# Long convolutions: GpSimd makes the imaginary half of each spectrum product beside VectorE's real half

## The chip, the cores and the metric

The kernel runs as one program on one core of one Trainium2 chip. The core has TensorE (PE in the views; its weight loads are PEld), VectorE (DVE), ScalarE (ACT), GpSimd (POOL), SyncE (SP) and 16 DMA engines. The metric is the device time of one launch in microseconds (us), the median of the timed runs. All arithmetic here is in float32.

## The reference, cut to what matters

The whole computation is a model of two layers of one kind followed by one layer of another, on 512 tokens of width 1024. In each of the first two layers a part of the token mixer, 256 channels wide, is a pair of long convolutions, one for each order, made with Fourier transforms:

```python
def fft_long_conv(u, k, d):
    l = u.shape[1]
    uf = u.astype(jnp.float32)
    uk = jnp.fft.rfft(uf, n=2 * l, axis=1) * jnp.fft.rfft(k, axis=0)[None]
    y = jnp.fft.irfft(uk, n=2 * l, axis=1)[:, :l]
    return (y + uf * d.astype(jnp.float32)).astype(u.dtype)

def hyena_mixer(h_hy, short_w, short_b, ..., bias_d):
    u = depthwise_conv(h_hy, short_w, short_b)
    v, x1, x2 = jnp.split(u, HY_ORDER + 1, axis=-1)
    k = hyena_filters(h_hy.shape[1], w1, b1, w2, b2, w3, b3, w4, freq)
    z = x1 * fft_long_conv(v, k[:, 0], bias_d[0])
    return x2 * fft_long_conv(z, k[:, 1], bias_d[1])
```

The product in `uk` is a complex one. With a spectrum of the signal (a, b) and one of the filter (c, d), its real half is ac - bd and its imaginary half is ad + bc.

## The kernel before, in words

**Weights.** Every large product is a stream of weight blocks. SyncE loads a block into one of four buffers `w_raw`. GpSimd makes of it a rounded part `w_hi` (L502, one TENSOR_SCALAR over the block) and a rest `w_lo` (L507, four TENSOR_TENSORs, each over a quarter), in two buffers each. TensorE then makes three matmuls for every 128 rows (L538 to L540). GpSimd does this in the order of a list of blocks, `plan`, and nothing else. Since there are two buffers, it makes a block when TensorE has finished the one two places before it. The 14 blocks of the mixer's input product (called w_in here) are followed in the list by the 8 of its output product (called w_out here). TensorE reaches w_out only behind the attention, long after the convolutions.

**The mixer.** For each of the two layers it runs these stages, in this order on VectorE and TensorE: the w_in blocks, and beside them, on VectorE, short convolutions (`hy`, L2110 to L2114) and the taps of another convolution (`y_conv`, L2082); the filters, windowed (`filt`, L2138 to L2143) and summed (L822 on TensorE, one column at a time, of `f_abs`, which ScalarE makes); their spectra (`spec`, L839 on TensorE, L2163 and L2164 on VectorE); the two long convolutions; keys, values and queries of the attention; the attention; w_out.

**One long convolution** (order `o`, 0 or 1, L2199 to L2241). TensorE turns the signal (L870) and transforms it (L882). Then there are two turns (`j`, 0 or 1), each over half of the frequencies. In a turn VectorE adds and subtracts the transforms of the even and odd tokens into `v_pm` (L2210, L2211: each `v_pm[:, s, 0]` is a real, each `v_pm[:, s, 1]` an imaginary part, for the two signs s, 256 channels each). It multiplies all of it with the filter's spectrum into `prod` (L2215, 1024 numbers in each of 128 partitions), multiplies crosswise (L2218, L2219), adds these two (L2220, the imaginary half, in `y_pm[:, :, 1]`), subtracts the two halves of `prod` (L2221, the real half), and makes sum and difference over the sign in `y_spec` (L2222, L2223). TensorE transforms that back (L896), adding the two turns up in the same banks. VectorE then adds the direct term and multiplies with the gate (L2236, L2241, for the two halves of the channels). Between the turns and L2236 of order 0 it also makes a normalisation of `y_conv` (L1738, L1751). Order 1 takes the result of order 0.

**What sets the order.** Every engine has a program of its own, written out by hand, and runs it in order. Engines wait for each other by counting semaphores. `step` lets a VectorE instruction count up `dve_link`; `link` does that and also waits until that instruction has written its result. Two turns in each of two convolutions in each of two layers make eight turns in all.

Of the kernel before, what the change touches and what calls it, by code (L numbers as in the profile page):

```python
# [163 lines left out]
def build(nc, d):  # L164
# [3 lines left out]
    with ctx:  # L168
# [43 lines left out]
        def mid(name, shape, at, dt=F32):  # L212
            return place(name, shape, dt, at)
# [19 lines left out]
        spec = mid("spec", [P, 2, 2, 2, 2, HYC], H_AT)  # L233

        dft = mid("dft", [P, 2, 2, 2, T // 2], H_AT + 24 * K1)
        odds = [mid(f"odds{i}", [P, T], H_AT + (32 + 2 * i) * K1) for i in range(2)]
        decay = mid("decay", [P, TB, T], H_AT + 40 * K1)
        filt = mid("filt", [P, 2, TB, 2, HYC], U_AT)
# [78 lines left out]
        def sem(name):  # L317
            return ctx.enter_context(nc.semaphore(name))
# [50 lines left out]
        consts_in = sem("consts_in")  # L369
        small_in = sem("small_in")  # L370
        tables_in = sem("tables_in")
        out_ready = sem("out_ready")
        pool_tick = sem("pool_tick")
        act_tick = sem("act_tick")
# [108 lines left out]

        @block.gpsimd
        def _(pool):
            n = 0
            for k, first, count in plan:
                def split(j, i=None):
                    m = n + j
                    raw = w_raw[m % RING][:, 0:k * P]  # L490
                    hi = w_hi[m % SPLIT][:, 0:k * P]
                    lo = w_lo[m % SPLIT][:, 0:k * P]

                    pool.wait_ge(w_loaded[m % RING], at_turn(16 * (m // RING + 1), 16, i))
                    if i is not None:
                        pool.sem_inc(pool_tick, 1)
                    if i is not None or m >= SPLIT:

                        pool.wait_ge(gemm_done, at_turn(m - SPLIT + 1, RING, i))
                        if i is not None:  # L500
                            pool.sem_inc(pool_tick, 1)
                    pool.tensor_scalar(hi, raw, 1.0, 1.0, ALU.mult, ALU.mult).then_inc(w_hi_ready, 1)  # L502
                    pool.wait_ge(w_hi_ready, at_turn(m + 1, RING, i))
                    size = k * P // PIECES
                    for q in range(PIECES):
                        part = slice(q * size, q * size + size)
                        ins = pool.tensor_tensor(lo[:, part], raw[:, part], hi[:, part].bitcast(F32), ALU.subtract)  # L507
                    ins.then_inc(w_split, 1)

                if count % RING:  # L510
                    for j in range(count):
                        split(j)
                else:
                    for j in range(RING):
                        split(j)
                    with pool.Fori(1, count // RING) as i:
                        for j in range(RING):
                            split(j, i)
                n += count
# [1182 lines left out]
        def _(dve):  # L1702
# [9 lines left out]
            def link(ins):  # L1712

                dve.wait_ge(dve_link, step(ins))
# [335 lines left out]
            def mixer(layer):  # L2050
# [148 lines left out]
                for o in range(2):  # L2199
                    w.aux += TB  # L2200
                    w.m += TB
                    for j in range(2):
                        a, m_odd = w.small()
                        a, m = w.small()
                        wait_taken(dve, m_odd)
                        small_done(a)
                        even, odd = (v.rearrange("p (h c) -> p h c", h=2) for v in (ring[m % 4][:, :], odds[j][:, :]))
                        if j:
                            dve.wait_ge(vec_ready, w.vec)
                        step(dve.tensor_tensor(v_pm[:, 0, :, :], even, odd, ALU.add))  # L2210
                        dve.tensor_tensor(v_pm[:, 1, :, :], even, odd, ALU.subtract).then_inc(taken[m % 4], 1)  # L2211
                        dve.wait_ge(dve_link, links[0])
                        wait_taken(dve, m)
                        k_ = spec[:, o, j, :, :, :]
                        step(dve.tensor_tensor(prod[:, :, :, :].rearrange("p s h c -> p s (h c)"),  # L2215
                                               v_pm[:, :, :, :].rearrange("p s h c -> p s (h c)"),
                                               k_.rearrange("p s h c -> p s (h c)"), ALU.mult))
                        step(dve.tensor_tensor(y_pm[:, :, 1, :], v_pm[:, :, 0, :], k_[:, :, 1, :], ALU.mult))  # L2218
                        link(dve.tensor_tensor(y_pm[:, :, 0, :], v_pm[:, :, 1, :], k_[:, :, 0, :], ALU.mult))  # L2219
                        link(dve.tensor_tensor(y_pm[:, :, 1, :], y_pm[:, :, 1, :], y_pm[:, :, 0, :], ALU.add))  # L2220
                        link(dve.tensor_tensor(y_pm[:, :, 0, :], prod[:, :, 0, :], prod[:, :, 1, :], ALU.subtract))  # L2221
                        step(dve.tensor_tensor(y_spec[:, j, 0, :, :], y_pm[:, 0, :, :], y_pm[:, 1, :, :], ALU.add))  # L2222
                        arrived(dve.tensor_tensor(y_spec[:, j, 1, :, :], y_pm[:, 0, :, :], y_pm[:, 1, :, :],  # L2223
                                                  ALU.subtract))
# [411 lines left out]
```

## Time and profile before

| | |
|---|---|
| Time, median of 3 runs | 3338.73 us (3336.09 to 3341.49) |
| The profiled execution: its own time | 3338.94 us |
| The profiled execution: its span | 3337.1 us |
| PE busy | 3119.1 us (93%) |
| DVE busy | 1599.8 us (48%) |
| POOL busy | 1882.9 us (56%) |
| Turns of the long convolutions | 4 between 569.8 and 612.8 us, 4 between 1689.6 and 1732.6 us |

The span is the time from the first to the last recorded instruction. The busy shares are means over stages that differ: in a stage of large products TensorE has hardly a gap, while in the convolutions it waits, and GpSimd has nothing to do. What a change in the convolutions is worth is read there, from who waits for whom, not from the shares.

### The profile page before, as it was taken

The numbers are of one execution on the slowest core, as the hardware profiler recorded it, in microseconds if no ns is written. First come the engines' busy times: TensorE is split into PE (matmuls) and PEld (weight loads), VectorE is DVE, ScalarE is ACT, GpSimd is POOL, SyncE is SP. The second block draws the span as 40 slices with busy tenths as digits, with TensorE's granted clock in tenths as the row PEclk, the third lists the DMA queues.
The fourth block names the chain that finished last, engine by engine and source line by source line (L and its number), as shares of the span: only waits on it lengthen the run. The fifth ranks groups of instructions, "written<-read, shape, count | busy, mean of one in ns | idle before, by whom it ended". The sixth has DMA issues, their size and how long they took to land.

```text
span 3337.1 us, 39172 instructions
## 1 busy us (share of the span) xinstructions
PE 3119.1 (93%) x14168; PEld 2404.4 (72%) x14168; DVE 1599.8 (48%) x2395; ACT 706.9 (21%) x1393; POOL 1882.9 (56%) x2079
## 2 busy tenths in 40 slices
PE   6999887899999999998889899997999999999998
PEld 5888664467888788886555688885777666677786
DVE  4313487764313521226867421226664688753414
ACT  2101112351101110011125210013432444420101
POOL 5867670016867777776200577774673332277866
PEclk9999997899999999999789999998999999999999
DMA  3323230002323233233100133232332111123322
GB/s 120 110 81 105 71 108 32 7 14 86 112 79 102 82 100 101 88 101 100 59 7 1 57 100 102 88 101 76 116 97 89 51 40 44 33 82 101 102 81 76
DMA packets 70225, 258.97 MB, mean 78 GB/s; under 512 B 7518, under 2 KB 10782, under 8 KB 69568
## 3 DMA queue, kind: packets, MB, share of 16 engines
q1 hardware_dynamic: 61344, 238.86, 22.3%
q10 hardware_dynamic: 8736, 18.17, 1.8%
q8 instruction: 91, 1.49, 0.2%
q14 instruction: 54, 0.44, 0.0%
HBM read 254.90 MB, written 2.10 MB: 77 GB/s over the span
## 4 chain that ended last, share of the span: by engine, by line
PE 42%; DVE 6%; ACT 1%; issue 1%; POOL 0%; DVEq 0%; ACTq 0%; POOLq 0%
PE psum L538 10%; PE psum L539 10%; PE psum L540 10%; PE psum L691 1%; PE psum L707 1%; PE psum L615 1%; PE psum L769 1%; PE psum L711 1%; PE psum L709 1%; DVE mx L1998 1%; DVE prob L2045 1%; PE psum L738 1%; DVE rinv L1738 1%; PE psum L641 0%; PE psum L978 0%
## 5 line engine op out<-in xcount | busy, mean ns | idle before, releaser
L507 POOL TENSOR_TENSOR w_lo<-w_raw,w_hi 128x256 fp32r<-128x256 f32 (+2 forms) x1660 | 1412.3, 881 | 34.6
L502 POOL TENSOR_SCALAR w_hi<-w_raw 128x1024 fp32r<-128x1024 f32 (+2 forms) x415 | 470.8, 1134 | 1397.3 <-PE psum L540 1185.5
L538 PE MATMUL psum<-u_hi,w_hi 128*128 128x512 f32 x2400 | 957.1, 399 | 40.7 <-DVE u_lo L1755 31.3
L539 PE MATMUL psum<-u_lo,w_hi 128*128 128x512 f32 x2400 | 944.2, 393 | 0.0
L540 PE MATMUL psum<-u_hi,w_lo 128*128 128x512 f32 x2400 | 943.2, 393 | 0.0
L538 PEld LDWEIGHTS psum<-u_hi,w_hi 128*128 128x128 f32 x2400 | 456.6, 190 | 169.7 <-issue 52.7
L540 PEld LDWEIGHTS psum<-u_hi,w_lo 128*128 128x128 f32 x2400 | 456.7, 190 | 97.4
L539 PEld LDWEIGHTS psum<-u_lo,w_hi 128*128 128x128 f32 x2400 | 457.4, 191 | 94.7 <-issue 3.0
L538 PE MATMUL psum<-h_hi,w_hi 128*128 128x512 f32 x960 | 374.0, 390 | 4.1 <-issue 4.1
L539 PE MATMUL psum<-h_lo,w_hi 128*128 128x512 f32 x960 | 373.5, 389 | 0.0
L540 PE MATMUL psum<-h_hi,w_lo 128*128 128x512 f32 x960 | 373.5, 389 | 0.0
L1861 DVE TENSOR_TENSOR htmp<-psum,rinv 128x512 f32<-128x512 f32 x88 | 60.9, 692 | 414.9 <-PE psum L540 414.9
L538 PEld LDWEIGHTS psum<-h_hi,w_hi 128*128 128x128 f32 x960 | 180.2, 188 | 44.3 <-issue 6.8
L540 PEld LDWEIGHTS psum<-h_hi,w_lo 128*128 128x128 f32 x960 | 180.2, 188 | 37.6
L539 PEld LDWEIGHTS psum<-h_lo,w_hi 128*128 128x128 f32 x960 | 180.2, 188 | 36.8
L1237 ACT ACTIVATE h_hi<-htmp 128x512 f32 (+1 forms) x120 | 75.9, 633 | 614.6 <-DVE htmp L1866 529.8
L1843 DVE SCALAR_TENSOR_TENSOR x<-psum,x 128x512 f32<-128x512 f32 x48 | 33.2, 692 | 337.8 <-PE psum L540 337.8
L1225 ACT ACTIVATE sg<-full 128x512 f32<-128x512 f32 x88 | 55.6, 632 | 579.0 <-DVE full L1858 579.0
L1880 DVE TENSOR_TENSOR h_lo<-htmp,h_hi 128x512 f32 (+1 forms) x120 | 113.7, 948 | 113.7 <-ACT h_hi L1237 113.7
L1794 DVE SCALAR_TENSOR_TENSOR x<-psum,x 128x512 f32<-128x512 f32 x64 | 44.3, 692 | 256.0 <-PE psum L540 256.0
L1858 DVE TENSOR_TENSOR full<-psum,rinv 128x512 f32<-128x512 f32 x88 | 60.9, 692 | 170.4 <-PE psum L540 170.3
L1187 ACT ACTIVATE sq<-x 128x512 f32<-128x512 f32 x72 | 45.4, 631 | 343.3 <-DVE x L1794 333.7
(305 smaller groups left out, 3401.9 us busy)
## 6 DMA issues: line engine op xcount, KB each, us to landing
w_raw<-in_w SPq DMA_DIRECT2D x335, 512.0 KB, 3.5
w_raw<-in_w SPq DMA_DIRECT2D x48, 768.0 KB, 4.1
w_raw<-in_w SPq DMA_DIRECT2D x32, 640.0 KB, 3.9
w_c<-in_w_c ACTq DMA_DIRECT2D x2, 2048.0 KB
x<-in_xt SPq DMA_DIRECT2D x1, 2048.0 KB, 8.4
decay<-in_decay ACTq DMA_DIRECT2D x4, 512.0 KB, 8.0
dft<-in_dft ACTq DMA_DIRECT2D x8, 256.0 KB, 10.9
idft<-in_idft ACTq DMA_DIRECT2D x2, 1024.0 KB, 5.9
```

The lines of the kernel that those rows point to most:

```text
L502: pool.tensor_scalar(hi, raw, 1.0, 1.0, ALU.mult, ALU.mult).then_inc(w_hi_ready, 1)
L507: ins = pool.tensor_tensor(lo[:, part], raw[:, part], hi[:, part].bitcast(F32), ALU.subtract)
L538: pe.matmul(out, hi[:, c, :], rhs_hi(c), start=(s == 0), stop=False)
L539: pe.matmul(out, hi[:, c, :], rhs_lo(c), start=False, stop=False)
L540: mm = pe.matmul(out, lo[:, c, :], rhs_hi(c), start=False, stop=(s == k - 1))
L1187: act.activation(sq[w.sq % 2][:, :], x[:, c, :], ACT.Square).then_inc(sq_ready, 1)
L1225: act.activation(sg[c % 2][:, :], full[c % 2][:, :], ACT.Silu).then_inc(gate_ready, 1)
L1237: act.activation(dst, htmp[c % 2][:, :], ACT.Copy).then_inc(h_hi_ready, 1)
L1794: dve.scalar_tensor_tensor(tile, ring[m % 4][:, :], scale, tile, ALU.mult, ALU.add).then_inc(taken[m % 4], 1)
L1858: dve.tensor_tensor(full[c % 2][:, :], ring[gate % 4][:, :], rinv[:, :], ALU.mult).then_inc(taken[gate % 4], 1)
L1861: dve.tensor_tensor(hid, ring[up % 4][:, :], rinv[:, :], ALU.mult).then_inc(taken[up % 4], 1)
L1880: dve.tensor_tensor(dst, htmp[c % 2][:, :], high.bitcast(F32), ALU.subtract).then_inc(h_ready, 1)
```

## The change

Of each turn's complex product VectorE keeps the real half: `prod` and the subtraction. GpSimd makes the imaginary half, with three instructions of 512 numbers per partition: a product into `y_pm[:, :, 1]`, a product into a new tile `imag`, and their sum into `y_pm[:, :, 1]`. It may start when VectorE has written `v_pm` (`pm_ready`, counted up by VectorE), waits for its own two products (`imag_made`), and reports the sum (`imag_ready`), for which VectorE waits before the first addition into `y_spec`.

GpSimd does the turns of a layer at one place of its program: behind the last w_in block and ahead of the first w_out block. The first two w_out blocks were made there while the last w_in blocks were being multiplied; they now follow all four turns of the layer.

```diff
+        imag = mid("imag", [P, 2, HYC], H_AT + 36 * K1)
...
         @block.gpsimd
         def _(pool):
-            n = 0
+            def imaginary(layer):
+
+                for o in range(2):
+                    for j in range(2):
+                        turn = 4 * layer + 2 * o + j + 1
+                        k_ = spec[:, o, j, :, :, :]
+                        pool.wait_ge(pm_ready, turn)
+                        pool.tensor_tensor(y_pm[:, :, 1, :], v_pm[:, :, 0, :], k_[:, :, 1, :], ALU.mult)
+                        pool.tensor_tensor(imag[:, :, :], v_pm[:, :, 1, :], k_[:, :, 0, :], ALU.mult)\
+                            .then_inc(imag_made, 1)
+                        pool.wait_ge(imag_made, turn)
+                        pool.tensor_tensor(y_pm[:, :, 1, :], y_pm[:, :, 1, :], imag[:, :, :], ALU.add)\
+                            .then_inc(imag_ready, 1)
+
+            n, layer = 0, 0
             for k, first, count in plan:
+                if count == 8 and k == 8 and layer < DEPTH:
+                    imaginary(layer)
+                    layer += 1
+
                 def split(j, i=None):
...
                         dve.wait_ge(dve_link, links[0])
                         wait_taken(dve, m)
+                        dve.sem_inc(pm_ready, 1)
                         k_ = spec[:, o, j, :, :, :]
-                        step(dve.tensor_tensor(prod[:, :, :, :].rearrange("p s h c -> p s (h c)"),
+                        link(dve.tensor_tensor(prod[:, :, :, :].rearrange("p s h c -> p s (h c)"),
                                                v_pm[:, :, :, :].rearrange("p s h c -> p s (h c)"),
                                                k_.rearrange("p s h c -> p s (h c)"), ALU.mult))
-                        step(dve.tensor_tensor(y_pm[:, :, 1, :], v_pm[:, :, 0, :], k_[:, :, 1, :], ALU.mult))
-                        link(dve.tensor_tensor(y_pm[:, :, 0, :], v_pm[:, :, 1, :], k_[:, :, 0, :], ALU.mult))
-                        link(dve.tensor_tensor(y_pm[:, :, 1, :], y_pm[:, :, 1, :], y_pm[:, :, 0, :], ALU.add))
                         link(dve.tensor_tensor(y_pm[:, :, 0, :], prod[:, :, 0, :], prod[:, :, 1, :], ALU.subtract))
+                        dve.wait_ge(imag_ready, 4 * layer + 2 * o + j + 1)
                         step(dve.tensor_tensor(y_spec[:, j, 0, :, :], y_pm[:, 0, :, :], y_pm[:, 1, :, :], ALU.add))
```

On VectorE, one turn (order 0, j = 0 of the first layer) stood like this before; the waits in brackets are for semaphores.

```order
L2211 TENSOR_TENSOR v_pm<-psum,odds_107 128x512
L2215 TENSOR_TENSOR prod<-v_pm,spec 128x1024 [waits taken1,dve_link]
L2218 TENSOR_TENSOR y_pm<-v_pm,spec 128x2x256
L2219 TENSOR_TENSOR y_pm<-v_pm,spec 128x2x256
L2220 TENSOR_TENSOR y_pm<-y_pm 128x2x256 [waits dve_link]
L2221 TENSOR_TENSOR y_pm<-prod 128x2x256 [waits dve_link]
L2222 TENSOR_TENSOR y_spec<-y_pm 128x512 [waits dve_link]
```

The same turn on VectorE in the changed kernel, whose line numbers differ:

```order
L2233 TENSOR_TENSOR v_pm<-psum,odds_108 128x512
L2238 TENSOR_TENSOR prod<-v_pm,spec 128x1024 [waits dve_link,taken1]
L2241 TENSOR_TENSOR y_pm<-prod 128x2x256 [waits dve_link]
L2243 TENSOR_TENSOR y_spec<-y_pm 128x512 [waits imag_ready,dve_link]
L2244 TENSOR_TENSOR y_spec<-y_pm 128x512
```

Three instructions are gone, and the subtraction and the first addition each wait for the one before. On GpSimd, the place between the last w_in block (L502 and L507 on `w_raw_53`) and the first w_out block (on `w_raw_54`) read like this before:

```order
L502 TENSOR_SCALAR w_hi_57<-w_raw_53 128x1024 [waits gemm_done,w_loaded1]
L507 TENSOR_TENSOR w_lo_59<-w_raw_53,w_hi_57 128x256 [waits w_hi_ready]
L507 TENSOR_TENSOR w_lo_59<-w_raw_53,w_hi_57 128x256 x3
L502 TENSOR_SCALAR w_hi_56<-w_raw_54 128x1024 [waits gemm_done,w_loaded2]
L507 TENSOR_TENSOR w_lo_58<-w_raw_54,w_hi_56 128x256 [waits w_hi_ready]
```

The same place on GpSimd in the changed kernel; the three rows of a turn stand there four times, once here:

```order
L529 TENSOR_TENSOR w_lo_59<-w_raw_53,w_hi_57 128x256 x3
L497 TENSOR_TENSOR y_pm<-v_pm,spec 128x2x256 [waits pm_ready]
L498 TENSOR_TENSOR imag<-v_pm,spec 128x512
L501 TENSOR_TENSOR y_pm<-y_pm,imag 128x2x256 [waits imag_made]
L524 TENSOR_SCALAR w_hi_56<-w_raw_54 128x1024 [waits gemm_done,w_loaded2]
```

The four turns stand ahead of all w_out blocks, and the first w_out block waits behind them. No instruction of TensorE, ScalarE or SyncE is moved.

## Rows read from the trace of the kernel before

**Rows 1.** The page's busy times by engine.

```profile
PE 3119.1 (93%) x14168; PEld 2404.4 (72%) x14168; DVE 1599.8 (48%) x2395; ACT 706.9 (21%) x1393; POOL 1882.9 (56%) x2079
```

**Rows 2.** Chain of waits, second layer's convolutions: start, us, engine, tile, line.

```profile
1690.99 1.23 DVE prod L2215
...
1694.91 0.69 DVE y_spec L2222
...
1696.33 0.69 DVE v_pm L2210
```

**Rows 3.** Timeline of DVE, first turn: start us, us, engine, line, operation, out<-in.

```profile
571.17 1.23 DVE L2215 TENSOR_TENSOR prod<-v_pm,spec 128x1024 f32<-128x1024 f32 x1
572.31 0.68 DVE L2218 TENSOR_TENSOR y_pm<-v_pm,spec 128x512 f32<-128x512 f32 x1
...
574.36 0.69 DVE L2221 TENSOR_TENSOR y_pm<-prod 128x512 f32<-128x512 f32 x1
575.09 0.69 DVE L2222 TENSOR_TENSOR y_spec<-y_pm 128x512 f32<-128x512 f32 x1
```

**Rows 4.** Timeline of PE: matmuls back from the spectra, both layers.

```profile
583.17 3.89 PE L896 MATMUL psum<-idft,y_spec 128*128 128x256 f32 x16 [2.78 <-DVE y_spec L2223]
...
1702.99 5.49 PE L896 MATMUL psum<-idft,y_spec 128*128 128x256 f32 x16 [2.78 <-DVE y_spec L2223]
```

**Rows 5.** Timeline of POOL: L507 undisturbed, by size, and L502 ahead of one.

```profile
47.88 1.05 POOL L502 TENSOR_SCALAR w_hi<-w_raw 128x1024 fp32r<-128x1024 f32 x1 [0.76 <-PE psum L540]
49.02 2.83 POOL L507 TENSOR_TENSOR w_lo<-w_raw,w_hi 128x256 fp32r<-128x256 f32 x4
...
158.23 3.92 POOL L507 TENSOR_TENSOR w_lo<-w_raw,w_hi 128x384 fp32r<-128x384 f32 x4
...
332.66 3.38 POOL L507 TENSOR_TENSOR w_lo<-w_raw,w_hi 128x320 fp32r<-128x320 f32 x4
```

**Rows 6.** Timelines of DVE (L2082) and POOL (L507): side by side, then DVE alone.

```profile
433.12 7.26 DVE L2082 SCALAR_TENSOR_TENSOR y_conv<-conv_pad,cols,y_conv 128x512 f32<-128x512 f32 x6
...
435.35 4.49 POOL L507 TENSOR_TENSOR w_lo<-w_raw,w_hi 128x256 fp32r<-128x256 f32 x4
...
508.00 2.86 DVE L2082 SCALAR_TENSOR_TENSOR y_conv<-conv_pad,cols,y_conv 128x512 f32<-128x512 f32 x4
```

**Rows 7.** Timeline of POOL: first w_out block, and the third.

```profile
493.79 1.10 POOL L502 TENSOR_SCALAR w_hi<-w_raw 128x1024 fp32r<-128x1024 f32 x1 [1.03 <-PE psum L540]
494.97 3.73 POOL L507 TENSOR_TENSOR w_lo<-w_raw,w_hi 128x256 fp32r<-128x256 f32 x4
...
736.40 1.06 POOL L502 TENSOR_SCALAR w_hi<-w_raw 128x1024 fp32r<-128x1024 f32 x1 [231.82 <-PE psum L540]
```

**Rows 8.** Timeline of DVE: L2082 beside those two blocks, both layers; then the filters.

```profile
496.19 3.73 DVE L2082 SCALAR_TENSOR_TENSOR y_conv<-conv_pad,cols,y_conv 128x512 f32<-128x512 f32 x4
...
502.13 3.66 DVE L2082 SCALAR_TENSOR_TENSOR y_conv<-conv_pad,cols,y_conv 128x512 f32<-128x512 f32 x4
...
1608.66 3.92 DVE L2082 SCALAR_TENSOR_TENSOR y_conv<-conv_pad,cols,y_conv 128x512 f32<-128x512 f32 x4
...
1614.79 4.39 DVE L2082 SCALAR_TENSOR_TENSOR y_conv<-conv_pad,cols,y_conv 128x512 f32<-128x512 f32 x4
```

**Rows 9.** Timeline of PE: what waits for the filters of the first layer.

```profile
519.60 13.81 PE L822 MATMUL psum<-ones,f_abs 128*128 128x1 f32 x64 [0.27 <-DVE filt L2138]
```

**Rows 10.** The instructions of L1861, which reads a bank and one tile: min/median/max ns.

```profile
L1861 DVE TENSOR_TENSOR htmp<-psum,rinv x88: 691/692/693, 42.3 to 2208.2; 128x512 f32<-128x512 f32 x88
```

**Rows 11.** Timeline of DVE behind the first layer's last turn.

```profile
615.04 0.75 DVE L2236 SCALAR_TENSOR_TENSOR prod<-hy,mx,psum 128x512 f32<-128x512 f32 x1 [2.27 <-PE psum L896]
615.82 0.75 DVE L2241 SCALAR_TENSOR_TENSOR hy<-prod,nb,hy 128x512 f32<-128x512 f32 x1
616.75 0.75 DVE L2236 SCALAR_TENSOR_TENSOR prod<-hy,mx,psum 128x512 f32<-128x512 f32 x1 [0.18 <-PE psum L896]
```

**Rows 12.** Window of the second layer: us, busy PE, PEld, DVE, ACT, POOL, PEclk, DMA.

```profile
1703.00:1710.00 7.00, 5.47 (x16) 4.05 (x16) 6.89 (x7) 0.00 (x0) 0.00 (x0) 0.76 0.00 0
```

More of the change, by code:

```diff
@@ L371, in build @@
         tables_in = sem("tables_in")
+        pm_ready = sem("pm_ready")
+        imag_made = sem("imag_made")
+        imag_ready = sem("imag_ready")
         out_ready = sem("out_ready")
```

## The prediction

> **What bounds the kernel now.** I read the page's busy times first. PE is busy for 93% of the span, DVE for 48% and POOL for 56% [rows 1]. That speaks against any worth of freeing VectorE, but it is a mean. So next I read the chain of waits in the convolutions of the second layer. There the chain runs through VectorE, one instruction after the other: `prod`, the products, the sum, both additions into `y_spec`, and then at once `v_pm` of the next turn [rows 2]. All four turns of the layer stand in it like this. The timeline of PE says the same from the other side: the matmuls L896 wait 2.78 us for `y_spec` [rows 4]. So a microsecond more or less in a turn is one more or less in the span, and there are eight turns. The timeline of DVE gives the turn: from the start of L2215 to that of L2222 it is 575.09 - 571.17 = 3.92 us [rows 3]. The other turns are alike.
>
> **VectorE's share of a turn.** L2218, L2219 and L2220 go. L2215 takes 1.23 us and now has to be waited for, about 1.27 us to the next start, and L2221 takes 0.73 us from start to start [rows 3]. VectorE could begin L2222 after 2.0 us. Were GpSimd's half free, that would save 1.92 us a turn and 15.4 us in all.
>
> **GpSimd's share.** The trace has no POOL instruction of 512 numbers, but three smaller sizes of the same operation, four at a time: 2.83 us for 256, 3.38 us for 320, 3.92 us for 384 [rows 5]. One is 0.71, 0.85 and 0.98 us, so 64 numbers more cost 0.136 us, and 512 should cost 0.98 + 2 x 0.136 = 1.25 us. A wait of POOL for its own result costs 0.09 us (1.05 us from 47.88, next start at 49.02) [rows 5]. I take 0.1 us for each of the two hand-overs between the engines. A turn is then 0.1 + 3 x 1.25 + 0.09 + 0.1 = 4.04 us, against 3.92 us. Even alone, GpSimd is not faster than the three instructions that it relieves and the subtraction behind them: +0.12 us a turn, +1.0 us for eight.
>
> The Trainium skill, page GPSIMD Engine Reference, section Engine selection, speaks against the change: it gives elementwise work to VectorE and calls GpSimd about 2x slower for two inputs. By that, one instruction would be an estimated 2 x 0.69 = 1.38 us, and a turn 0.4 us longer than by my line through three sizes, 3.1 us in all. No row here has that size on POOL, so the sum goes by the line.
>
> **The two beside each other.** For the first half of its work GpSimd runs beside VectorE's `prod` and subtraction, and both read two SBUF tiles. The nearest rows are L2082 beside L507. Four L2082 alone take 2.86 us, 0.715 each; beside L507 six take 7.26 us, 1.21 each, which is 1.69 times as long, and L507 takes 4.49 instead of 2.83 us, 1.59 times [rows 5, 6]. In milder places it is 3.73 against 2.86 us for L2082 (1.30 times) and 3.73 against 2.83 us for L507 (1.32 times) [rows 7, 8]. Heavy: VectorE's 2.0 us become 3.4 us, in which POOL loses 3.4 x (1 - 1/1.59) = 1.26 us, so a turn is 5.30 us, +1.38. Mild: 2.6 us, POOL loses 0.63 us, a turn is 4.67 us, +0.75. In both VectorE is done first and the turn ends with GpSimd. I take +1.3 us, near the heavy end: in the mild rows the engines had other instructions between, here both start at the same moment and read without pause. Eight turns: **+10.4 us**, with the ends +1.0 (no disturbance at all) and +18.6 us (POOL disturbed through all three, 3.75 x 1.59 + 0.29 = 6.25 us a turn), of which 6 to 11 us are likely. Queued behind VectorE's new wait are L2222, L2223 and the next `v_pm`, and for these TensorE waits; nothing else on VectorE could fill the time.
>
> **The two w_out blocks, ahead.** They were made early, beside the last w_in blocks [rows 7], and beside VectorE's taps. VectorE has no gap there, up to the filters, for which TensorE waits and then runs L822 for 13.81 us [rows 9]. So that stretch is on the path. In the first layer the two groups of four L2082 take 3.73 and 3.66 us, against 2.86 alone: 0.87 + 0.80 = 1.67 us [rows 6, 8]. In the second they take 3.92 and 4.39 us: 1.06 + 1.53 us, of which the first is partly due to the last w_in block, which stays; I take 2.3 us. With the blocks gone from there: **-4.0 us**, ends -4.3 and 0 (if TensorE or ScalarE take over as the bound).
>
> **The two w_out blocks, behind.** They now start right after the layer's last imaginary half. TensorE needs them only behind the attention: the third one was made at 736.40, the moment the first had been used, after 231.82 us without work [rows 7]. So that they are made some 120 us later (from 493.79 to behind the last turn) costs nothing, nor do SyncE's loads behind them. But for about 8 us they run beside L2222, L2223 and both pairs of L2236 and L2241. An instruction that reads a bank and one tile isn't disturbed: L1861 takes 691 to 693 ns in all of 88 cases, all of them in stages where POOL works [rows 10]. So L2236 costs nothing. L2222 and L2223 run beside a POOL instruction with one input: 0.15 us each. The two L2241 [rows 11]: 0.2 and 0.4 us. That is 0.9 us a layer, **+1.8 us**, ends 0 and +4.0 (four times 0.5 us, the heavy ratio, in two layers).
>
> The Trainium skill, page GPSIMD Engine Reference, section Key points, says that GpSimd shares its SBUF interfaces with VectorE, with contention where a DVE instruction has two SBUF inputs. By that rule, which rows 6 and 10 bear out, the price stands; without it the sum would be +1.0 us of the turns and nothing of either move.
>
> **Sum.** 10.4 - 4.0 + 1.8 = +8.2 us on the profiled execution's own time of 3338.94 us (span 3337.1 us and 1.8 us around it), so 3347.1 us. The median of the runs shown is 3338.73 us, 0.2 us away, which I leave out.
>
> **Rivals.**
> - *Mild disturbance, no measurable change.* +0.75 us a turn is +6.0, with -4.0 for the front and +1.0 behind: +3.0 us, 3342 us. For it: rows 8 show the mild case with the same instructions. Against it: the first two POOL products fall wholly beside VectorE.
> - *GpSimd keeps VectorE's pace; faster.* If its instruction took the 0.69 us of VectorE's, a turn would be 2.4 us, -1.5 x 8 = -12.2, and with -4.0 and +1.8 it ends at 3324.5 us. This decides once a POOL instruction takes less than (3.92 - 0.29) / 3 = 1.21 us, disturbance included. Against it: 384 numbers already take 0.98 us undisturbed [rows 5].
> - *The front gains nothing.* If the filters' stage is held by TensorE's 13.81 us in another way than by its start [rows 9], the -4.0 is missing: 3351 us. Against it: L822 starts on a VectorE instruction.
> - *TensorE's clock.* The same 16 matmuls L896 take 3.89 us in one layer and 5.49 us in the other, where the granted clock was 0.76 over the window, between the 1.2 and 2.4 GHz levels [rows 4, 12]. With longer waits ahead of them, four such groups more at the lower level would add 4 x 1.6 = 6.4 us: 3353.5 us. Against it: both waits were 2.78 us, so the wait alone doesn't set the level.
>
> **Chances.** The forecast 0.48, mild disturbance 0.30, clock 0.10, no gain in front 0.07, GpSimd keeping pace 0.05. The range is 3340 to 3353 us: it holds the mild case and most of the two slow ones. What a measurement of this kernel can tell from no change is about 0.2%, 6.7 us. The forecast lies just beyond it, and about a quarter of its chance lies within. So slower is 0.36 + 0.10 + 0.07 and a little for mild cases at their upper end, 0.55; same 0.40; faster 0.05.
>
> **What would show it.** In the changed profile each turn, from `prod` to the first `y_spec`, should take 4.7 to 5.3 us, VectorE idle for 1 to 2 us of it and released by POOL's addition; POOL's products should take 1.6 to 2.0 us and its addition, beside an idle VectorE, 1.25 us; `prod` should take nearly 2 us. The L2082 groups behind the last w_in block should take 2.86 us, and the filters start 1.7 and 2.3 us earlier. POOL should make two w_out blocks right after the fourth turn. The prediction is wrong if a turn takes under 4.4 us, if POOL's addition differs from 1.25 us, or if the time from the first turn's start to the attention grows by something other than the turns.

## The result, and the profile after

| | median us | range, runs |
|---|---|---|
| before | 3339.69 | 3336.09 to 3341.49, 10 |
| changed | 3346.67 | 3344.22 to 3351.88, 10 |

The ratio of the runs is 1.0025, with a 95% interval of 1.0015 to 1.0035: slower by 7.0 us. The prediction was +8.2 us, 3347.1 us, in a range of 3340 to 3353. The profiled execution of the changed kernel is one of its long ones: its own time was 3351.69 us, its span 3349.9 us, 12.8 us more than the span before. So this profile is read for single durations, and sums are checked against the medians.

The chain of waits in the second layer's order 0, in the changed kernel (start us, us, engine, tile, line), answers to [rows 2]:

```profile
1696.21 0.61 DVE v_pm L2233
1696.82 0.04 DVEq L2236
1696.87 0.07 issue
1696.93 1.27 POOL y_pm L497
1698.20 2.21 POOL imag L498
1700.41 0.07 issue
1700.48 1.60 POOL y_pm L501
1702.08 0.03 issue
1702.11 0.02 DVEq L2242
1702.13 0.05 issue
1702.18 0.69 DVE y_spec L2243
```

Before, the chain ran through VectorE alone. Now it leaves VectorE after `v_pm`, runs through GpSimd's three instructions, and comes back for `y_spec`. The three take 1.27 + 2.21 + 1.60 = 5.08 us of it, the hand-overs 0.11 us out and 0.10 us back, the wait inside 0.07 us. VectorE's side of the first turn, on its timeline, answers to [rows 3]:

```profile
570.93 2.34 DVE L2238 TENSOR_TENSOR prod<-v_pm,spec 128x1024 f32<-128x1024 f32 x1
573.30 1.64 DVE L2241 TENSOR_TENSOR y_pm<-prod 128x512 f32<-128x512 f32 x1
576.17 0.69 DVE L2243 TENSOR_TENSOR y_spec<-y_pm 128x512 f32<-128x512 f32 x1 [1.23 <-POOL y_pm L501]
```

GpSimd's side of the same turn:

```profile
570.92 1.27 POOL L497 TENSOR_TENSOR y_pm<-v_pm,spec 128x512 f32<-128x512 f32 x1 [79.35 <-DVEq L2236]
572.15 2.24 POOL L498 TENSOR_TENSOR imag<-v_pm,spec 128x512 f32<-128x512 f32 x1
574.48 1.59 POOL L501 TENSOR_TENSOR y_pm<-y_pm,imag 128x512 f32<-128x512 f32 x1
```

From `prod` to the first `y_spec` it is 576.17 - 570.93 = 5.24 us, against 3.92 us before; the eight turns take 5.23 to 5.25 us. `prod` went from 1.23 to 2.34 us and the subtraction from 0.69 to 1.64 us, and still VectorE waits 1.23 us.

The ends of these five instructions (start plus duration) follow one another: GpSimd 572.19, VectorE 573.27, GpSimd 574.39, VectorE 574.94, GpSimd 576.07 us. Each ends 0.55 to 1.13 us behind the one before, which is 0.14 to 0.15 us less than it takes undisturbed (1.27 us for GpSimd's, 1.23 and 0.69 us for VectorE's). So the two engines take turns by whole instructions, and the one that started first is not slowed. Here that is GpSimd's first product, 0.01 us ahead of `prod`, and 0.01 to 0.02 us ahead in all eight turns. This reading is worked out from the rows; no run changed who starts first.

The stretches of the two kernels, from the starts and ends of named VectorE instructions in the two profiles (first layer / second layer; a plus is time lost):

| stretch | difference, us |
|---|---|
| start of w_in to the first `filt` | -1.78 / -2.35 |
| first `filt` to the first `v_pm` | +1.16 / -1.37 |
| both turns of order 0 | +2.73 / +2.73 |
| gate of order 0 and TensorE's transforms to the next `v_pm` | +0.16 / +0.71 |
| both turns of order 1, up to the end of the last `y_spec` | +4.00 / +3.98 |
| from there to the end of the last gate | +2.70 / +2.65 |
| the attention's preparation | 0.00 / +0.01 |

These rows add up to 15.3 us, more than the span's 12.8 us. Some 2.9 us are given back in the third layer, which the change doesn't touch; other differences outside the rows are under 1 us. TensorE's timeline there, before and after; the granted clock over these matmuls was 0.50 and 1.00:

```profile
2904.51 3.68 PE L769 MATMUL psum<-pt,v 128*64 128x128 f32 x32 [0.69 <-ACT pt L1324]
```

```profile
2919.77 1.97 PE L791 MATMUL psum<-pt,v 128*64 128x128 f32 x32 [0.69 <-ACT pt L1346]
```

These 32 matmuls make 1.7 us of it, and their neighbours, also at a higher clock, the rest. The second profiles of both kernels (e10 and e7 below) show 3.68 and 1.97 us again. Why the clock differs there was not tested.

Two turns cost 2.73 us. Order 1 costs 1.27 us more, all of it in its last two instructions, which ran beside the first w_out block. On the timeline of VectorE behind the first layer's last turn, answering to [rows 11]:

```profile
616.81 1.44 DVE L2243 TENSOR_TENSOR y_spec<-y_pm 128x512 f32<-128x512 f32 x1 [1.24 <-POOL y_pm L501]
618.18 1.21 DVE L2244 TENSOR_TENSOR y_spec<-y_pm 128x512 f32<-128x512 f32 x1
623.35 0.75 DVE L2257 SCALAR_TENSOR_TENSOR prod<-hy,mx,psum 128x512 f32<-128x512 f32 x1 [3.97 <-PE psum L918]
624.14 0.93 DVE L2262 SCALAR_TENSOR_TENSOR hy<-prod,nb,hy 128x512 f32<-128x512 f32 x1
```

GpSimd beside them:

```profile
616.68 1.04 POOL L524 TENSOR_SCALAR w_hi<-w_raw 128x1024 fp32r<-128x1024 f32 x1
617.80 3.53 POOL L529 TENSOR_TENSOR w_lo<-w_raw,w_hi 128x256 fp32r<-128x256 f32 x4
```

L2243 took 1.44 instead of 0.69 us, beside a GpSimd instruction with a single input, which had started 0.13 us earlier and was not slowed itself. L2257, which reads a bank, took 0.75 us as ever, and the gate L2262 0.93 us.

### The profile page after: what moved, and what is told of

It reads as the page before. It is cut to its first block, busy times and chain, and to the rows that moved or that the text cites. A ratio compares the mean times of both kernels' runs of the same rounds, so it can differ in the third digit from the quotient of the medians.

```text
span 3349.9 us, 39180 instructions
## 1 busy us (share of the span) xinstructions
PE 3123.0 (93%) x14168; PEld 2409.0 (72%) x14168; DVE 1599.3 (48%) x2371; ACT 706.9 (21%) x1393; POOL 1919.7 (57%) x2103
## 4 chain that ended last, share of the span: by engine, by line
PE 42%; DVE 5%; ACT 1%; POOL 1%; issue 1%; DVEq 0%; ACTq 0%; POOLq 0%
PE psum L560 10%; PE psum L561 10%; PE psum L562 10%; PE psum L713 1%; PE psum L729 1%; PE psum L637 1%; PE psum L791 1%; PE psum L733 1%; PE psum L731 1%; PE psum L760 1%; DVE mx L2020 1%; DVE prob L2067 1%; PE psum L663 0%; PE psum L1000 0%; PE psum L650 0%
## 5 line engine op out<-in xcount | busy, mean ns | idle before, releaser
L497 POOL TENSOR_TENSOR y_pm<-v_pm,spec 128x512 f32<-128x512 f32 x8 | 10.1, 1267 | 208.4 <-DVEq L2236 208.4
```

## The experiments

All runs below were timed beside the kernel before, whose median was 3339.86, 3340.03 and 3340.27 us in the three groups.

**e1: the two w_out blocks first.** The changed kernel with its turns behind the two blocks:

```diff
-                if count == 8 and k == 8 and layer < DEPTH:
-                    imaginary(layer)
-                    layer += 1
+                turns = count == 8 and k == 8 and layer < DEPTH
...
                     for j in range(RING):
+                        if turns and j == SPLIT:
+                            imaginary(layer)
+                            layer += 1
                         split(j)
```

> The changed kernel, but GpSimd makes the first two w_out blocks before the four turns of a layer, where they were made before the change. Theory (the turns are what costs): each turn still takes 5.24 us from prod to the first y_spec against 3.92 before, 8 x 1.32 = +10.6 us, the L2082 groups beside the two blocks are slow again (3.7 us and more), so nothing is won in front and nothing lost behind: about 3350 us, 3 us slower than the changed kernel. Rival (where the two blocks are made is what costs, since the profile of the changed kernel shows some 4 us a layer lost behind the last turn): the time falls back to within 2 us of the kernel before.

Measured: 3351.63 us, ratio 1.0038 (1.0025 to 1.0051), 5.0 us above the changed kernel where 3 were expected. Turns 5.23 to 5.25 us, the front within 0.2 us of before, order 1 at +2.71 us, as much as order 0. With the blocks in their old place the turns cost 11.8 us by the medians and 10.9 us in the profile. The rival fell.

**e2: the blocks between the orders.** The call of `imaginary` split in two, one order ahead of the two blocks and one behind:

```diff
                     for j in range(RING):
+                        if turns and j == 0:
+                            imaginary(layer, 0)
+                        if turns and j == SPLIT:
+                            imaginary(layer, 1)
+                            layer += 1
                         split(j)
```

> The changed kernel, but GpSimd makes the first two w_out blocks between the turns of order 0 and those of order 1, where VectorE waits some 9 us for TensorE. Theory: turns +10.6 us, front -4.0 us, nothing behind: 3346 us. If the blocks behind the last turn really cost the changed kernel 4 us a layer in most executions, this kernel is 8 us faster than the changed one and level with the one before (3339 us); if the profile overstates them, it is less than 3 us faster than the changed one.

Measured: 3348.24 us, ratio 1.0024 (1.0015 to 1.0033), above both expectations, and not told apart from the changed kernel (its interval is 1.0015 to 1.0035). The place was not what I had meant. GpSimd began the blocks right after order 0's last sum, not in VectorE's idle time. On VectorE's timeline:

```profile
585.37 1.44 DVE L2246 TENSOR_TENSOR y_spec<-y_pm 128x512 f32<-128x512 f32 x1 [1.23 <-POOL y_pm L501]
586.73 1.20 DVE L2247 TENSOR_TENSOR y_spec<-y_pm 128x512 f32<-128x512 f32 x1
587.86 3.34 DVE L1763 RECIPROCAL rinv<-std 128x512 f32<-128x512 f32 x1
591.23 2.17 DVE L1776 SCALAR_TENSOR_TENSOR y_conv<-y_conv,cols,rinv 128x512 f32<-128x512 f32 x2
```

The additions and L1776 (1.42 us for two before) are slowed, and so is the first gate (L2265, 1.13 us); the reciprocal is not. That is 1.27 + 1.12 us a layer, in a stretch that has no gap, so this run does not test the idle place; e8 does.

**e3 and e4: the kernel before, only the two blocks moved.** GpSimd waits for a semaphore before the first w_out block. In e3 VectorE counts it up after the gate of order 0, in e4 after the last turn's subtraction; the diff is e3's:

```diff
+                if count == 8 and k == 8 and layer < DEPTH:
+                    layer += 1
+                    pool.wait_ge(blocks_may, layer)
...
+                    if o == 0:
+                        dve.sem_inc(blocks_may, 1)
```

> The kernel before with all products on VectorE; only the first two w_out blocks are made later, when VectorE has finished order 0 and waits for TensorE. Theory: the L2082 groups take 2.86 us each, the front is 4.0 us shorter over the two layers, turns stay at 3.92 us, nothing is lost elsewhere: 3335.7 us, faster than both kernels. Rival (the front is not on the path, or TensorE's clock gives it back): no change from before, 3339.7 us.

> The kernel before with all products on VectorE; the first two w_out blocks are made from the subtraction of the last turn on, so in the place where the changed kernel makes them. Front -4.0 us as in the run with the blocks in VectorE's idle time. Behind: by the prediction's price +1.8 us, so 3337.5 us; by the profile of the changed kernel (both additions into y_spec 1.3 us longer together, and some 2.7 us more until the gate) 4 us a layer, +8 us, so 3343.7 us. The difference to the run with the blocks in the idle time is the price of the place.

Measured: e3 3333.96 us, ratio 0.9979 (0.9970 to 0.9988), faster than both kernels; e4 3340.45 us, 1.0003 (0.9994 to 1.0011). In e3 the groups of four L2082 are no longer slowed, which answers to [rows 8]:

```profile
496.33 2.85 DVE L2087 SCALAR_TENSOR_TENSOR y_conv<-conv_pad,cols,y_conv 128x512 f32<-128x512 f32 x4
...
501.39 2.85 DVE L2087 SCALAR_TENSOR_TENSOR y_conv<-conv_pad,cols,y_conv 128x512 f32<-128x512 f32 x4
```

Moving the blocks won 5.9 us by the medians. In e3's profile the front itself is 1.78 and 1.40 us shorter in the two layers; another 1.69 us is gone in the stretch behind it in the first layer, a size that e10 below also shows with nothing changed. The bad place behind costs 3340.45 - 3333.96 = 6.5 us by the medians, between e4's two expectations. Its profile shows 2.2 us a layer of it, in the two additions (1.57 and 1.21 us) and both gates (1.29 and 1.13 us); the rest is not explained, and e4's runs spread from 3336.84 to 3353.56 us.

**e5: one after the other.** VectorE's wait for `imag_ready` ahead of `prod` instead of behind the subtraction:

```diff
                         dve.sem_inc(pm_ready, 1)
+                        dve.wait_ge(imag_ready, 4 * layer + 2 * o + j + 1)
...
-                        dve.wait_ge(imag_ready, 4 * layer + 2 * o + j + 1)
```

> The changed kernel, but VectorE waits for GpSimd's imaginary half before it starts prod, so that the two never run beside each other in a turn. Theory (GpSimd's own length and the mutual disturbance make the turn): GpSimd's three instructions take 1.25 to 1.27 us each, prod 1.23 and the subtraction 0.69 us as before the change, and a turn from prod's old place to the first y_spec is 4.0 + 2.0 = 6.0 us, only 0.8 us more than side by side (5.24). So of the 2.0 us of VectorE's work that lie beside GpSimd's 0.8 are hidden and 1.2 lost to disturbance. Rival (the hand-overs between the engines are what costs, not the disturbance): GpSimd's second product still takes 2.2 us here.

Measured: one execution, 3360.58 us. GpSimd's timeline, one turn:

```profile
568.83 1.28 POOL L497 TENSOR_TENSOR y_pm<-v_pm,spec 128x512 f32<-128x512 f32 x1 [78.19 <-DVEq L2236]
570.07 1.28 POOL L498 TENSOR_TENSOR imag<-v_pm,spec 128x512 f32<-128x512 f32 x1
571.42 1.26 POOL L501 TENSOR_TENSOR y_pm<-y_pm,imag 128x512 f32<-128x512 f32 x1
```

So the 1.25 us worked out from three smaller sizes was right, and the hand-overs are small: the rival fell. Two turns of order 0 are 3.96 us longer than before, 1.98 each, against 1.37 side by side. Of VectorE's 2.0 us only 0.6 are hidden by running beside GpSimd.

**e6: one product on GpSimd.** It makes `imag` alone; VectorE makes the other product and the sum:

```diff
-                        pool.tensor_tensor(y_pm[:, :, 1, :], v_pm[:, :, 0, :], k_[:, :, 1, :], ALU.mult)
...
-                        pool.tensor_tensor(y_pm[:, :, 1, :], y_pm[:, :, 1, :], imag[:, :, :], ALU.add)\
...
+                        link(dve.tensor_tensor(y_pm[:, :, 1, :], v_pm[:, :, 0, :], k_[:, :, 1, :], ALU.mult))
...
                         dve.wait_ge(imag_ready, 4 * layer + 2 * o + j + 1)
+                        link(dve.tensor_tensor(y_pm[:, :, 1, :], y_pm[:, :, 1, :], imag[:, :, :], ALU.add))
```

> GpSimd makes only one of the two crosswise products; VectorE makes prod, the other product, the subtraction and the sum. Theory: GpSimd's product is ready in time, VectorE waits for nothing, but its prod is slowed while GpSimd works: the undisturbed sum is 3.3 us, the disturbance some 1.0 us, so a turn is 4.2 to 4.4 us, still over 3.92, +3 us over eight turns; with the front shortened and the two blocks behind the last turn as in the changed kernel about 3339 to 3340 us, between the kernels. Rival (the disturbance only shifts time while GpSimd is late anyway): the turn is 3.3 us, -5 us over eight turns, about 3331 us.

Measured: 3344.40 us, 1.0015 (1.0006 to 1.0024). The turn is 4.30 us, within the 4.2 to 4.4 us expected. VectorE and GpSimd in one turn:

```profile
571.44 2.34 DVE L2234 TENSOR_TENSOR prod<-v_pm,spec 128x1024 f32<-128x1024 f32 x1
573.70 0.68 DVE L2237 TENSOR_TENSOR y_pm<-v_pm,spec 128x512 f32<-128x512 f32 x1
```

```profile
571.42 1.28 POOL L497 TENSOR_TENSOR imag<-v_pm,spec 128x512 f32<-128x512 f32 x1 [79.64 <-DVEq L2232]
```

`prod` is 1.11 us longer beside one GpSimd product of 1.28 us, which saved VectorE one instruction of 0.6 us. The rival, a turn of 3.3 us, fell. The time came out 4 to 5 us above the expectation. The fourth turn of each layer took 6.07 us: with its product done so early, GpSimd began the w_out blocks beside the rest of that turn. I had not counted that. The first TENSOR_SCALAR of these blocks, which started while `prod` was running, took 2.02 us instead of 1.04.

**e7: the changed kernel again.**

> The changed kernel once more, for a second profile beside more times. Theory (the 2.7 us that the first profile lost in each layer between the last turn and the gate are TensorE's matmuls at the lower clock, which not every execution has): turns again 5.24 us and both additions into y_spec of the last turn again 1.3 us longer, but the stretch from there to the gate 0 to 1.6 us longer in at least one layer; time 3346 to 3347 us. Rival (it is the two blocks on GpSimd beside it): the stretch is again 2.7 us longer in both layers.

Measured: 3345.86 us, ratio 1.0019 (1.0010 to 1.0028). Turns 5.23 to 5.25 us; the stretch from the last `y_spec` to the gate +1.60 us in both layers, at the upper end of what I had written, against +2.70 and +2.65 in the first profile. The same 16 matmuls on TensorE's timeline, in the first profile and in this one:

```profile
619.44 6.60 PE L918 MATMUL psum<-idft,y_spec 128*128 128x256 f32 x16 [3.15 <-DVE y_spec L2244]
```

```profile
618.69 5.49 PE L918 MATMUL psum<-idft,y_spec 128*128 128x256 f32 x16 [3.91 <-DVE y_spec L2244]
```

The mean granted clock over a window around each was 0.55 and 0.72. In the kernel before they took 3.89 us in the second layer (1732.62 us in its chain of waits), and over the same place in the first layer the clock was 1.00. So these matmuls make up the stretch: 5.49 - 3.89 = 1.60 and 6.60 - 3.89 = 2.71 us.

The step from 5.49 to 6.60 us differs from one execution to the next. The step from 3.89 to 5.49 us does not look like chance. With slow turns this group was at 5.4 us or more behind the last turn in all four layers of the two profiles of this kernel, and in e2 behind order 0, where its blocks stand. It was at 3.89 us in e2 behind order 1 and in e8 below behind both orders, where no block runs beside. Against it: e1, with no block there, lost 1.6 us in that stretch in its second layer, and e4, with fast turns and the blocks there, kept 3.89 us. So slow turns and the blocks' place together probably bring the first 1.6 us, and the rival had a part of the truth; no run tested it alone.

**e8: turns on GpSimd, blocks in the idle time.** As e2, with the wait of e3 before the blocks:

```diff
                         if turns and j == 0:
                             imaginary(layer, 0)
+                            pool.wait_ge(blocks_may, layer + 1)
```

> The changed kernel's turns with the two w_out blocks made where VectorE waits for TensorE between the orders (GpSimd waits for the gate of order 0 first). Theory (turns and blocks add up): the run of the kernel before with the blocks there gave 3334.0 us; eight turns at +1.33 us add 10.6, so 3344.6 us, and no stretch but the turns differs from that run. Rival (turns and blocks act on each other): more than 2 us away from that.

Measured: 3342.21 us, 1.0009 (1.0000 to 1.0018). Turns 5.23 to 5.25 us, nothing lost behind either order. It is 2.4 us below the sum of the parts, just beyond the 2 us at which the rival begins. Beside +10.9 us in the turns the profile shows the stretch of L904 before order 1 shorter by 1.42 and 1.39 us. TensorE's timeline:

```profile
596.29 8.57 PE L909 MATMUL psum<-v_tok,dft 128*128 128x256 f32 x32 [0.79 <-ACT v_tok L1173]
```

These 32 matmuls took 10.16 us in the first profile of the changed kernel, but 8.58 us in its second (e7), whose blocks are elsewhere. So this gain does not come from the blocks' place. In e3, with the fast turns, that stretch was as before. What sets the clock there was not settled.

**e9: beside each other, for nothing.** VectorE does the whole turn; GpSimd's three instructions write tiles that nobody uses, and VectorE waits for them behind its last addition. In part, against the changed kernel:

```diff
-                        pool.tensor_tensor(y_pm[:, :, 1, :], v_pm[:, :, 0, :], k_[:, :, 1, :], ALU.mult)
+                        pool.tensor_tensor(imag2[:, :, :], v_pm[:, :, 0, :], k_[:, :, 1, :], ALU.mult)
...
-                        pool.tensor_tensor(y_pm[:, :, 1, :], y_pm[:, :, 1, :], imag[:, :, :], ALU.add)\
+                        pool.tensor_tensor(imag2[:, :, :], imag2[:, :, :], imag[:, :, :], ALU.add)\
...
+                        step(dve.tensor_tensor(y_pm[:, :, 1, :], v_pm[:, :, 0, :], k_[:, :, 1, :], ALU.mult))
+                        link(dve.tensor_tensor(y_pm[:, :, 0, :], v_pm[:, :, 1, :], k_[:, :, 0, :], ALU.mult))
+                        link(dve.tensor_tensor(y_pm[:, :, 1, :], y_pm[:, :, 1, :], y_pm[:, :, 0, :], ALU.add))
```

> VectorE does all of a turn as in the kernel before; GpSimd does its three instructions beside it into tiles that nobody uses, and VectorE waits for them only behind the turn. This measures what GpSimd's reading and writing alone costs VectorE. Theory (while a GpSimd instruction runs from SBUF, VectorE's instructions with two SBUF inputs hardly proceed, and the other way round): GpSimd's 3.8 us of work come off VectorE's time nearly whole, so the 3.92 us from prod to y_spec become 6 us or more, and prod takes 2.3 us again. Rival (each slows the other by the ratios 1.6 to 1.7 of the prediction's rows): VectorE's 3.92 us become at most 3.92 x 1.69 = 6.6 us, but prod takes 1.23 x 1.69 = 2.1 us and GpSimd's first product 2.0 us, not 1.27.

Measured: one execution, 3364.47 us. The turn takes 7.15 to 7.18 us (8.30 in each layer's last). VectorE's and GpSimd's timelines:

```profile
569.40 2.34 DVE L2239 TENSOR_TENSOR prod<-v_pm,spec 128x1024 f32<-128x1024 f32 x1
571.66 1.75 DVE L2242 TENSOR_TENSOR y_pm<-v_pm,spec 128x512 f32<-128x512 f32 x1
573.34 1.75 DVE L2243 TENSOR_TENSOR y_pm<-v_pm,spec 128x512 f32<-128x512 f32 x1
575.12 0.69 DVE L2244 TENSOR_TENSOR y_pm<-y_pm 128x512 f32<-128x512 f32 x1
```

```profile
569.38 1.28 POOL L498 TENSOR_TENSOR imag<-v_pm,spec 128x512 f32<-128x512 f32 x1 [78.19 <-DVEq L2237]
570.62 2.25 POOL L499 TENSOR_TENSOR imag<-v_pm,spec 128x512 f32<-128x512 f32 x1
572.95 1.59 POOL L502 TENSOR_TENSOR imag<-imag,imag 128x512 f32<-128x512 f32 x1
```

VectorE loses 7.17 - 3.92 = 3.25 us beside 3.8 us of GpSimd's work: three instructions, 1.11 + 1.07 + 1.07 us. GpSimd's first instruction loses nothing. The rival with even ratios fell. The ends again follow one another, GpSimd and VectorE in turn, so this is close to taking turns at one resource. It is not that GpSimd always goes first. Its second product waits here for `prod`, and in e8 a w_out block began 0.12 us after VectorE's gate, which kept its 0.75 us. GpSimd's timeline there:

```profile
593.59 1.53 POOL L523 TENSOR_SCALAR w_hi<-w_raw 128x1024 fp32r<-128x1024 f32 x1 [8.38 <-DVEq L2269]
```

That instruction takes 1.04 us undisturbed: here GpSimd waited.

**e10: the kernel before again.**

> The kernel before once more, for a second profile. Turns 3.92 us. It shows how far TensorE's stretches at the lower clock differ from one execution to the next with nothing changed: I expect single stretches in the convolutions to differ by 1.4 to 1.6 us and the span by up to 3 us.

Measured: 3340.88 us. One stretch (first `filt` to the first `v_pm`, first layer) 1.63 us longer, the others within 0.3 us, the span 1.9 us longer. A difference of about 1.6 us in a single stretch of a single profile is therefore not put down to a change here.

**e11 and e12: the taps in a bank.** If VectorE is disturbed only where it reads two SBUF tiles, one of the two can be moved to PSUM. e11 is the kernel before with this edit; e12 has the wait of e3 as well:

```diff
-                            acc = y_conv[:, t, :]
+                            acc = banks[4 + t][:, :]
...
-                                ins = dve.scalar_tensor_tensor(acc, src, c("conv_w", TAPS * t + tap), acc,
+                                out = acc if tap < TAPS - 1 else y_conv[:, t, :]
+                                ins = dve.scalar_tensor_tensor(out, src, c("conv_w", TAPS * t + tap), acc,
```

> The kernel before, all products on VectorE and the two w_out blocks where they were; only the sum over the taps (L2082) is kept in two PSUM banks that are free in that stage instead of in SBUF, the last tap writing y_conv. Each L2082 then reads one tile from SBUF and one bank. Theory (GpSimd disturbs VectorE only where it reads two SBUF tiles): each L2082 takes 0.75 us also beside GpSimd; in the profile before they took 13 us a layer more than that, on a stretch where VectorE has no gap, so 6 to 13 us a layer are won: 3314 to 3328 us, the fastest so far. Rival (it is GpSimd's and VectorE's common use of SBUF at all, or the stretch is held by TensorE): under 4 us won in all.

> The same with the two w_out blocks made in VectorE's idle time between the orders. Theory: beside taps that read a bank the two blocks disturb nothing, so moving them wins nothing more: within 2 us of the run with the taps in banks alone. Rival (the 5.9 us that moving them won in the run without banks have another cause than the taps): another 4 to 6 us faster.

Measured: e11 3312.71 us, ratio 0.9916 (0.9902 to 0.9929); e12 3313.69 us, 0.9921 (0.9907 to 0.9934). The instructions of L2082, min/median/max ns, in the kernel before and in e11:

```profile
L2082 DVE SCALAR_TENSOR_TENSOR y_conv<-conv_pad,cols,y_conv x120: 734/752/1534, 433.1 to 1649.1; 128x512 f32<-128x512 f32 x120
```

```profile
L2083 DVE SCALAR_TENSOR_TENSOR psum<-conv_pad,cols,psum x116: 739/751/756, 432.6 to 1623.5; 128x512 f32<-128x512 f32 x116
```

The other 4 of L2083, the last taps, write `y_conv` and take 743 to 748 ns. The median is the same in both kernels and only the slow ones are gone: the longest went from 1534 to 756 ns, with the same GpSimd work beside. The front is 13.3 and 12.9 us shorter in the two layers. That is 26.2 us of the 27.6 us between the medians. And moving the two blocks wins nothing more, which fits that in e3 it was mainly their disturbance of the taps. Both kernels beat the one before and the changed one.

## Why the prediction was right

**What bounds the kernel.** Right. The turns are on the path: +1.32 us a turn in every profile of the changed turns, and e1, which differs from the kernel before in the turns alone, is 11.8 us slower.

**GpSimd's share.** Right. 1.25 us for 512 numbers was predicted, 1.26 to 1.28 us measured undisturbed (e5). 4.04 us for the turn alone was predicted; in e5 the wait for GpSimd is 4.01 us on VectorE. The estimate of 1.38 us by the Trainium skill (page GPSIMD Engine Reference, section Engine selection) was too high: the ratio here is 1.27 / 0.69 = 1.84, not 2.

**The disturbance.** The sum was right, +1.3 against +1.32 us a turn, but the picture of it was not. I had both engines slowed by steady ratios, POOL's two products at 1.6 to 2.0 us each and its addition at 1.25 us. The profile shows 1.27, 2.24 and 1.59 us, and `prod` at 2.34, not "nearly 2". Of the three tests that the prediction set itself, two came out against it: POOL's addition is not 1.25 us, and the time up to the attention grew by more than the turns. The better picture is that of whole instructions taking turns: one GpSimd instruction takes 1.07 to 1.11 of its 1.27 us away from VectorE, and a VectorE instruction holds GpSimd up in the same way. The size for a turn was right although the picture was not, and that is partly luck: I had chosen +1.3 near the heavy end of a range from +0.75 to +1.38.

**The blocks, ahead.** Right in place and mechanism; -4.0 us was expected. The first profile of the changed kernel shows -1.78 and -2.35 us up to the filters, 4.1 us together, and there the groups of L2082 take 2.86 us as expected. e3's median says -5.9 us, which the range given, 0 to -4.3, does not hold. Part of it may be TensorE's clock (the next stretch of e3's first layer is 1.69 us shorter), which e10 shows to be of the size of chance.

**The blocks, behind.** Mis-sized. +1.8 us was predicted. e7 against e8, the same turns with the blocks behind or in the idle time, is 3345.86 - 3342.21 = 3.7 us. I gave L2222 and L2223 0.15 us each, on the ground that a GpSimd instruction with one input would hardly disturb; they lost 0.75 and 0.53 us. The two gates were priced at 0.6 us and lost 0.2 us. No row stood behind the 0.15 us: [rows 6] and [rows 8] price only pairs of instructions with two inputs each. The rest is TensorE's clock in L918, +1.6 to +2.7 us a layer in the profiles, which I had put with a rival and not into this price.

**The sum.** 10.4 - 4.0 + 1.8 = 8.2 us was predicted. Measured were 7.0 us, and 5.8 in e7. By the medians the steps from the kernel before through e3 and e8 to e7 are front -5.9, turns +8.2 (clock included), behind +3.7. That they add up to about e7's time is no check, since each step starts where the last one ended. Taken in another order, through e1 and e8, the same three are turns +11.8, front -9.4, behind +3.7. So the sizes depend on each other by 3.5 us, and no single price of the turns or of the front is shown by the medians; by the profiles the turns are +10.9 and the front about -4, as predicted. Against these, at the end of the second layer's convolutions e7's profile is 10.6 us behind the kernel before and the first profile 16.0 us; the third layer's clock then gives back some 3 us. That the total came within 1.2 us of the forecast is in part luck: the place behind was priced too low, and parts that the prediction did not have made up for it, the third layer's 3 us in both profiles and in e7 the stretch of L904 before order 1, 2.8 us.

**The rivals.** Mild disturbance is out (a turn of 4.67 us; it was 5.24). GpSimd keeping VectorE's pace is out (e5). "The front gains nothing" is out (e3). The clock rival was no alternative but a part that comes on top, and it has two signs. L918 behind the last turn lost 1.6 to 2.7 us a layer to it, and the third layer won some 3 us. The changed kernel's runs spread over 7.7 us (3344.2 to 3351.9), those of the kernel before over 5.4.

## What to carry to other kernels

Before giving half of a VectorE chain to GpSimd, see whether both would read SBUF at once: here a GpSimd instruction of 1.27 us cost VectorE 1.1 us, so moving 1.9 us of VectorE's work made each turn 1.3 us longer. The same disturbance was already in the kernel, unseen, in a stretch where VectorE was the bound; a running sum kept in a free PSUM bank removed it, and 27 us with it. And where GpSimd has work with slack, its place in the program is a price: let it wait for a moment when VectorE waits for something else. And a sum of several terms that meets the measured total shows none of them: look at each term in the trace, and at the stretches that the change should leave alone.

## What the runs showed of the hardware

- GpSimd's TENSOR_TENSOR of 512 float32 numbers in 128 partitions takes 1.26 to 1.28 us undisturbed; VectorE's takes 0.69.
- Beside VectorE instructions with two SBUF inputs the first of GpSimd's instructions, 0.01 to 0.02 us ahead of `prod`, kept its 1.27 us in all turns, while VectorE lost 1.11 us; the second took 2.24 us. Where VectorE was 0.12 us ahead (e8), it kept its 0.75 us and GpSimd's TENSOR_SCALAR took 1.53 instead of 1.04 us.
- A GpSimd instruction with one input disturbs as well: VectorE's addition took 1.44 instead of 0.69 us beside one that had started 0.13 us earlier and kept its 1.04 us.
- Not disturbed, beside the same GpSimd work: VectorE instructions that read a bank and one tile (0.75 us for L2257, 739 to 756 ns for all 116 of L2083) and the reciprocal with one input (3.34 us).
- TensorE took 3.89, 5.49 and 6.60 us for the same 16 matmuls in three executions, and 8.57 and 10.16 us for the same 32. In the third layer, which no run changed, 32 others took 3.68 us at a granted clock of 0.50 in both profiles of the kernel before, and 1.97 us at 1.00 in the first profile of the changed one.
